# Order of the convolution taps, weight splits and value evacuation in the DeltaNet mixer of a hybrid transformer block

**Profiler page.** The page is one execution under the profiler, slowest core; times in us unless marked ns, Lnnn a source line. Parts: engine busy times, 40 slices in busy tenths (PEclk is TensorE's granted clock), DMA queues, the critical chain, the costliest instruction groups (busy, mean ns, idle before and its releaser), DMA issues. The chain is left out here.

```text
span 645.3 us, 8845 instructions; the slowest of 8 cores (637.8 to 645.3 us)
## 1 busy us (share of the span) xinstructions
PE 472.1 (73%) x3320; PEld 294.1 (46%) x3320; DVE 340.6 (53%) x861; ACT 167.5 (26%) x308; POOL 208.3 (32%) x214
## 2 busy tenths in 40 slices
PE   4696999889997989899889987970633455444555
PEld 1364785667776777576667654640100011111111
DVE  3757556448664767365364311278555455654441
ACT  3545522335133524353421212231100100010000
POOL 0530622010403140010010100068778576567610
PEclk9797999989989999989999999995876565576677
DMA  8733965304310441039321088969999999999992
GB/s 254 212 70 78 282 215 203 124 1 175 121 67 0 164 132 67 1 94 301 128 79 54 1 269 269 320 213 333 318 323 333 310 327 334 328 327 326 333 327 85
DMA packets 30842, 127.40 MB, mean 197 GB/s; under 512 B 4408, under 2 KB 5176, under 8 KB 27088
## 3 DMA queue, kind: packets, MB, share of 16 engines
q0 software_dynamic: 18432, 67.12, 31.7%
q1 hardware_dynamic: 12368, 59.72, 29.1%
HBM read 126.54 MB, written 0.28 MB: 197 GB/s over the span
## 5 line engine op out<-in xcount | busy, mean ns | idle before, releaser
L1802 DVE SCALAR_TENSOR_TENSOR pf_product<-query_w,pf_h_rows 128x1024 f32<-128x1024 f32 x57 | 69.8, 1225 | 75.8 <-DMA query_w<-in_down,pf_index 75.6
L1616 PE MATMUL ps<-out_w,pf_spread 128*64 128x512 f32 x160 | 61.9, 917 | 58.5 <-DVE pf_spread L1813 46.2
L53 PE MATMUL ps<-h_lo,w_hi 128*128 128x512 f32 x160 | 74.6, 466 | 15.4 <-ACT mb_x L518 7.9
L1546 POOL DMA_INDIRECT query_w<-in_down,pf_index x57 | 55.5, 974 | 83.5 <-DVE pf_rest L1765 51.2
L54 PE MATMUL ps<-h_hi,w_lo 128*128 128x512 f32 x160 | 66.1, 413 | 0.0
L55 PE MATMUL ps<-h_hi,w_hi 128*128 128x512 f32 x160 | 66.0, 413 | 0.0
L1616 PEld LDWEIGHTS ps<-out_w,pf_spread 128*64 128x64 f32 x160 | 13.8, 194 | 105.3 <-DVE pf_spread L1813 56.3
L1616 PE MATMUL ps<-pf_up_rest,pf_spread 128*64 128x512 f32 x96 | 34.9, 863 | 33.2 <-DVE pf_spread L1813 28.6
L1551 POOL DMA_INDIRECT out_w<-in_up,pf_index x40 | 48.0, 1200 | 10.8 <-issue 9.7
L453 POOL TENSOR_SCALAR late<-late,mb_gcol 128x128 f32<-128x128 f32 x32 | 24.3, 775 | 78.7 <-DMA late<-rows_dram 78.7
L53 PEld LDWEIGHTS ps<-h_lo,w_hi 128*128 128x128 f32 x160 | 32.1, 201 | 33.2 <-issue 17.2
(11 more groups left out here) (279 smaller groups left out, 928.3 us busy)
## 6 DMA issues: line engine op xcount, KB each, us to landing
late<-in_w_small SPq DMA_DIRECT2D x18, 1024.0 KB, 6.9
late<-in_w_kv SPq DMA_DIRECT2D x24, 512.0 KB, 7.7
late<-in_w_proj SPq DMA_DIRECT2D x3, 2048.0 KB, 13.6
out_w<-in_w_out SPq DMA_DIRECT2D x2, 2048.0 KB, 13.2
query_w<-in_w_query SPq DMA_DIRECT2D x2, 2048.0 KB, 24.7
late<-in_w_query SPq DMA_DIRECT2D x2, 2048.0 KB, 16.5
mb_x<-in_xT SPq DMA_DIRECT2D x4, 512.0 KB, 7.6
late<-rows_dram SPq DMA_DIRECT2D x8, 256.0 KB, 6.0
```

Of the source, the lines that this page charges most:

```text
L53: pe.matmul(out, w_hi, x_lo, start=first, stop=False)
L1546: pool.indirect_dma_start(down_slot(n), None, down_dram, rows(n)).then_inc(down_in[n % DOWN_RING], 16)
L1616: ins = pe.matmul(ps[halves[half], bank, part], x, weights[:, columns[half]][:, part], start=first, stop=last)
L1802: dve.scalar_tensor_tensor(out=product[:, n % 2, :], in0=down_slot(n), scalar=1.0, in1=h_rows[:], op0=ALU.mult, op1=ALU.mult, accum_out=do ...
```

**Timings so far.**

| | before |
|---|---|
| median of 3 runs | 656.12 us (651.1 to 672.54) |
| the profiled execution, its own time | 647.15 us |
| its span | 645.3 us |
| PE busy | 472.1 us (73%) |
| DVE busy | 340.6 us (53%) |
| ACT busy | 167.5 us (26%) |
| POOL busy | 208.3 us (32%) |
| DMA, mean over the span | 197 GB/s |

**Reference program.**

```
h = RMSNorm(x);  z = h @ W_in
A = chunked band attention over q, k, v of mixer A
# mixer B, gated DeltaNet, 8 heads of 128:
qkv = silu(causal_short_conv(qkv_raw, conv_w))      # four taps on each channel
q, k = l2_normalize(q) * 128**-0.5, l2_normalize(k)
T = inverse(I + strict_lower(beta*k @ k.T * decay)) # in each chunk
v_new = u - w @ state                               # chunked delta rule
o = qd @ state + attn @ v_new
state = state * exp(g_last) + kd.T @ v_new
x = x + W_out(sigmoid(g_A)*(A @ P_A) + sigmoid(g_B)*(B @ P_B))
x = x + PEER(RMSNorm(x))      # product-key retrieval over 16384 experts
```

**Patch.** Four places in the order of work are changed; no instruction is added, removed or resized. ScalarE evacuates the first half of the values (v0) ahead of the logarithm of the first keys' sums, where it came behind it. VectorE does the first three taps (k0) and the scaled output of the pair before ahead of the copy of the turned blocks into T, where both came behind it. The low part of weight piece 1 moves from the end of level 5 to behind Xv of chunk 3, and that of piece 2 from behind Q of chunk 1 to behind Xv of chunk 1. The three taps of v0 move from behind Q of chunk 2 to behind Xv of chunk 2.

```
--- before.py
+++ after.py
@@ -316,7 +316,7 @@
         small = Stream(ctx, nc, "mbs", [w_small[n] for n in range(len(tiles))], 2,
                        late[:, 1].rearrange("p (s k) (b c) -> p s (k b) c", s=2, c=P), freed)
         act_front = Steps(sem("act_front"), ["raw_k0", "raw_q0", "raw_k1", "raw_q1", "silu_k0", "silu_q0", "silu_k1",
-                                             "square_k0", "square_k1", "silu_q1", "square_q", "ln_k0", "raw_v0", "ln_k1",
+                                             "square_k0", "square_k1", "silu_q1", "square_q", "raw_v0", "ln_k0", "ln_k1",
                                              "ln_q", "root_k", "root_q", "raw_v1", "decay", "silu_v0", "silu_v1", "merged"])
         act_core = Steps(sem("act_core"), both(["k_tok", "v_tok"]))
         act_decay = Steps(sem("act_decay"), ["rate", "e", "ln", "inv", "egc", "egl", "bcol", "ecols"])
@@ -558,11 +558,11 @@
                 own("silu_q1", f)
                 act.activation(sq_q[:], y_q[:], ACT.Square).then_inc(act_front.sem, 1)
                 ln_and_exp()
+                evacuate("v", 0, f, F0, TOK, 0, raw_v[:, 0], vT[:, 0])
                 for x in X:
                     act.wait_ge(pe_front.sem, pe_front.after(f"sums_k{x}", f))
                     act.activation(var_k[:, x], ps[:, F1, :], ACT.Ln, bias=biases[:, 0:1]).then_inc(act_front.sem, 1)
                     if x == 0:
-                        evacuate("v", 0, f, F0, TOK, 0, raw_v[:, 0], vT[:, 0])
                         split(f, 2)
                 act.wait_ge(pe_front.sem, pe_front.after("sums_q", f))
                 act.activation(var_q[:].rearrange("p x t -> p (x t)"), ps[:, F1, 0:2 * OWN], ACT.Ln,
@@ -1269,15 +1269,15 @@
                 for x in X:
                     dve.tensor_tensor(TT[:, x].rearrange("p m (b i) -> p m b i", i=EIGHT), W8[:, x].unsqueeze(2).to_broadcast(among64),
                                       blocks64, ALU.mult).then_inc(done, 1)
+                if p:
+                    scaled_output(p - 1)
+                front.go(CONV - 1)
                 if f is None:
                     band_queries_scaled()
                     w.low(dve, PAIRS + 1, (1,))
                 for x in X:
                     pe(f"T0_{x}")
                     dve.tensor_copy(T[:, x], of(LOWER[x], 0)).then_inc(done, 1)
-                if p:
-                    scaled_output(p - 1)
-                front.go(CONV - 1)
                 if f is None:
                     band_scores(0)
                     w.low(dve, PAIRS + 1, (2,))
@@ -1300,8 +1300,6 @@
                     front.go(CONV - 1)
                     if f is not None and l == FROM_LEVEL:
                         w.low(dve, f + 1, (0,))
-                    if f is not None and l == LEVELS - 1:
-                        w.low(dve, f + 1, (1,))
                     if f is None and l == 3:
                         band_scores(1)
                         band_inverse(0)
@@ -1337,6 +1335,10 @@
                     for x in X:
                         pe(f"X{c}_{x}")
                         dve.tensor_scalar(Xv[:, x], ps[:, PAIR[x], OF_X], col(bcol, x), None, ALU.mult).then_inc(done, 1)
+                    if f is not None and c in (3, 1):
+                        w.low(dve, f + 1, ({3: 1, 1: 2}[c],))
+                    if c == 2:
+                        front.go(CONV - 1)
                     if f is None and c == 3:
                         band_scores(3)
                     if f is None and c == 2:
@@ -1349,9 +1351,7 @@
                             own(f"Q{c + 1}_{x}")
                             dve.scalar_tensor_tensor(out=Q[:, x], in0=Q[:, x], scalar=egl[:, 2 * p + x, c:c + 1],
                                                      in1=ps[:, TURN[x], OF_Q], op0=ALU.mult, op1=ALU.subtract).then_inc(done, 1)
-                    front.go({3: 0, 2: 3, 1: 0, 0: 3}[c])
-                    if f is not None and c == 1:
-                        w.low(dve, f + 1, (2,))
+                front.go(CONV - 1)
                 assert f is None or front.n == len(TAPS) + 2
 
             w.lo_made.open(dve)
```

**Outcome.** The edit saved 3.7% of the run time.

| | before | after |
|---|---|---|
| median | 661.01 us (4 runs, with the three from above) | 629.8 us (4 runs, 628.3 to 648.33) |
| the profiled execution, its own time | 647.15 us | 628.9 us |
| its span | 645.3 us | 627.1 us |
| ratio | | 0.963, 95% interval 0.953 to 0.973 |

Runs in which one die was slowed by its clock are left out of the ratio on both sides. The kernel is faster by 3.7%, some 24 us of 656. A second measurement gave 0.966 (0.956 to 0.976) and a median of 629.13 us.

What follows compares the result with a forecast made beforehand. TensorE was taken to bound the mixers: 16 us won from four waits, plus 3 us of clock, minus 3 us of new waits, gave 16 us, 656 to 640 us. The range was 631 to 652 us.

Steps and rivals of the forecast that it cites:

- TensorE bounds the mixers: In the mixers, round 1: TensorE busy 60.42 of 67.50 us at clock 0.95; the rest largely waits on VectorE or ScalarE.
- four waits of 24.0 us together: TensorE's waits for R 9.9 us, raw_v0 7.0, prod before the levels 5.2, prod before the last product 1.9; 16 us won.
- the clock would add 1 us a round, 3 us in all: TensorE's clock, 0.95 over a round, loses at most 3.4 us in dips after the gaps; 3 us in all won.
- 3 us would go to new waits in the same chain: In TensorE's chain in rounds 0 to 2: 3 us taken off the gain for new waits.
- The way to the other side: Chain from Q to R to X itself the limit; about 5 us won, 651 us; chance 0.34 for within 2%.

**Why the prediction had the cause right and the size too small.**

The cause of the outcome: the new order took about 16 us of waits off TensorE in the three rounds whose order was changed, and because the gaps before R and before the last product went, TensorE's clock stayed at 2.4 GHz, which was worth another 8 us. On core 1, whose rounds took 210.8 us before and 186.4 after, TensorE's waits in them fell from 21.5 to 5.2 us; the rest, 8.0 us, is the clock, up from 0.95 to 1.00, and TensorE's busy time fell by about as much, from 189.0 to 180.3 us, with the same matmuls. In the mean over the cores it is 14.9 us of waits and 7.8 us of clock.

- That TensorE bounds the mixers and VectorE's and ScalarE's order makes its waits: right. With the same instructions, three rounds became 24.3 us shorter on core 1, and PEER, which follows, started 23.4 us earlier and kept its length to 1 us (medians over the cores).
- That four waits of 24.0 us together would give back 16 us: right. In their place stand 7.1 us: 2.7 for R in handoffs of at most 0.2 us each, 2.3 for prod and 2.1 before the values. Of the 7.0 us before the values, 1.9 lie ahead of round 0, not in the rounds where the forecast put all of it, and there only 0.6 us went.
- That the clock would add 1 us a round, 3 us in all: this is the step that failed. The forecast saw the dips, put their price at 3.4 us a round at most, and took less than a third of it. Measured, most of it came back, 8.0 us on core 1 against at most 10.2, 3.4 a round. With useless matmuls in the gaps of the kernel before, 27 a round, and VectorE's order left as it was, 22 of 24 rounds ran at a clock of 1.00 instead of 3, and round 1 fell from 67.9 to 65.6 us. In the changed kernel with the three taps of v0 alone put back, two cores with 2.9 and 2.7 us of waits in round 1 took 63.84 us at a clock of 0.95 and 60.39 at 1.00.
- That 3 us would go to new waits in the same chain: the other part that was mis-sized. On core 1 the new waits come to 1.4 us in the three rounds: 0.5 for Q, and 0.9 for ScalarE's copy of the raw output at the end of round 2, which the forecast did not name. For Q it counted 0.5 us a round for v0 taps that outlast the wait before Q by 0.46 us; TensorE lost 0.15 us there in round 1 on core 0, because its products with Xv, 0.44 us, lie between the one that VectorE waits for and the one that needs Q.
- The way to the other side, in which the chain from Q to R to X is itself the limit and only 5 us are won: did not happen. TensorE's waits for R fell to 0.2 us each, and it has filler work in most steps of the chain.

The sum was 16 us and 640 us; about 24 us were won (3.7%), and the median of 629.8 us lies below the 631 us that the forecast gave as its low end; the ratio of 0.963 on the 656 us from which it counted gives 632.

The parts, each measured by itself: with the value evacuation and the first taps alone moved the kernel took 0.983 of the time before, mostly by waits (6.8 us of the 9.2 us that the three rounds gained in the mean), with a clock of 1.00 in only 3 of 24 rounds. With the value taps and the weights' low parts alone moved it took 0.980, half of it waits (2.8 us of the 5.8 us that round 1 gained) and half clock, with 23 of 24 rounds at 1.00. The value taps are the heaviest single piece tried: put back alone, they brought the changed kernel from about 0.964 to 0.981. The low part of weight piece 1 put back alone gave 0.968, with a wait of 0.9 us. What the evacuation and what the first taps are worth was not tried apart.

The Trainium skill, page "TensorE: Matmul & The Clock Gate", section "A second HAM failure mode: psum-queue depth-cycling", tells of a kernel in which short idle times between groups of matmuls make the clock swing between half and full, at the cost of throughput. The trace agrees here: the clock is seen at 1.00 and at 0.50, and it fell less than 1 us behind a gap of 0.93 us and inside gaps of 1.9 us; TensorE was busy some 3 us less in a round once it stayed at 1.00.

**What to carry to other kernels.**

Where an engine with filler work of its own stands in a chain of short handoffs, put the filler right behind the step that hands over, into the wait for the answer, and not in front of the next step; compare its length with the idle time in the row of that wait. When gaps of TensorE are to be closed, look at the granted clock in windows of a few microseconds behind each: if it falls there, price the dips as a term of their own: here 8 of at most 10 us came back when the gaps at both places went. To tell the clock from the waits, compare cores of one kernel that differ in clock alone, or let TensorE do useless work in the gap.

**What the runs showed of the hardware that was not expected.**

- A gap does not bring a dip by itself. In the kernel before a dip stood behind a gap of 0.93 us at the last product, yet with that gap alone put back only 2 of the 16 rounds that had it lost clock; gaps of 1.6 us at level 3 and 1.4 us before the second half of the values, with the others gone, left it at 1.00 in 23 of 24 rounds, and yet taking these two away from the kernel before brought its mean clock over the three rounds from 0.953 to 0.965; a gap of 1.94 us before R brought it down on some cores and not on others, in 8 of 24 rounds. What the gaps at the two places do together was seen (3 of 24 rounds at 1.00), but what in the stretch decides it stays open.
- The order of work on VectorE moves it against GpSimd. In round 1 of the changed kernel the low part of weight piece 2 took 2.73 us for two instructions and not 1.28, while GpSimd added the masks to the bias. VectorE's lines, then GpSimd's:

```profile
187.19 1.28 DVE L108 TENSOR_TENSOR w_lo<-late,w_hi 128x512 fp32r<-128x512 f32 x2
197.38 2.73 DVE L108 TENSOR_TENSOR w_lo<-late,w_hi 128x512 fp32r<-128x512 f32 x2
201.32 2.30 DVE L1211 TENSOR_TENSOR mb_squares<-mb_x 128x512 f32<-128x512 f32 x2
```

```profile
196.60 5.87 POOL L473 TENSOR_TENSOR mb_squares<-mb_squares,h_full 128x512 f32<-128x512 f32 x4
```

  All eight cores show it, at 2.73 to 2.77 us. The 1.45 us went into the wait before Q of chunk 1, where TensorE then waited 0.28 us. The Trainium skill, page "GPSIMD Engine Reference", section "1. Specifications", says that GpSimd shares its SBUF interfaces with VectorE and that they contend when a VectorE instruction has two SBUF inputs; these have two, and the trace agrees.
